# One decoder layer on one core: bias rows stored once and flipped by a product, projection weights issued directly behind x, x transposed before it is normalised

### What is the reference?

```python
a = rms_norm(h, g_attn[i])                      # x * rsqrt(mean(x*x) + 1e-6) * g
proj = a @ w_in[i]                              # 1024 x 3080: 6 groups of 512 columns, and 8 gate columns
fq, fk = rms_norm(heads(proj[fox q]), g_fox_q[i]), rms_norm(heads(proj[fox k]), g_fox_k[i])
logf = log_sigmoid(proj[fox gates] + b_f[i])
fox_out = fox_attention(fq, fk, fv, logf)       # 8 heads of 64, scores + cumsum(logf) differences, causal
dq, dk = rms_norm(...), rms_norm(...)           # 4 heads, each two maps of 64
bias = take(rel_table, t5_bucket(rel))          # one number for each head and each q - k
pr = softmax(s1 + bias) - lam * softmax(s2 + bias)
diff_out = rms_norm(pr @ v, g_subln[i]) * (1.0 - lam_init)
h = h + concat(fox_out, diff_out) @ w_out[i]
h = h + moe(rms_norm(h, g_mlp[i]), ...)         # top 4 of 32 experts; w1 1024 x 2048, w2 1024 x 1024 each
gate = sigmoid(rms_norm(h, g_ple[i]) @ w_ple_gate[i])
h = h + gate * (p[i] @ w_ple_proj[i])
```

### What was edited?

The bias rows are stored to DRAM once for each head. They are read back in 128 rows, each one element further on, so that they come in the reverse order of rows; PE multiplies them by an anti-diagonal matrix (`anti`, step `flip`), and ACT copies the product to `t5`. SyncE issues the 12 loads of projection weights directly behind x, without waiting for the small parameters. PE transposes x as it was loaded; the gain is applied to the columns as before, and each token's norm factor `rstd` is multiplied in later: into the squares and the scaling of q and k, into the copy of v, and into the gate logits. The product that makes the bias rows moves behind the gate columns, and the constants of the heads become the step `head` behind unit 0.

```diff
@@ -57,9 +57,9 @@
-ORDER = ([("proj", 0), ("cum", 0)]
+ORDER = ([("proj", 0), ("head", 0), ("cum", 0)]
          + [s for u in range(1, 5) for s in (("proj", u), ("qkT", u - 1))]
-         + [("proj", 5), ("sc", 0), ("sc", 1)]
+         + [("flip", 0), ("proj", 5), ("sc", 0), ("sc", 1)]
          + [("proj", 6), ("pt", 0), ("pt", 1), ("sc", 2), ("sc", 3)]
          + [("proj", 7), ("qkT", 6), ("pv", 0), ("pv", 1), ("pt", 2), ("pt", 3), ("sc", 4), ("sc", 5)]
          + [("proj", 8), ("qkT", 7), ("pv", 2), ("pv", 3), ("pt", 4), ("pt", 5), ("sc", 6), ("sc", 7)]
@@ -110,6 +110,7 @@
         junk = aT[:, :, :].rearrange("p k t -> p (k t)").rearrange("p (h n) -> p h n", h=TT)
         ident = sb("ident", [P, P])
         upper = sb("upper", [P, P])
+        anti = sb("anti", [P, P])
         ones = sb("ones", [P, P])
         gcols = sb("gcols", [P, 3 * KD])
         wf = sb("wf", [P, KD, FOX_HEADS])
@@ -158,6 +159,7 @@
         dqT, dkT = at(5152, 4, T), at(6176, 4, T)
         fv, dv = at(7200, TT, GROUP), at(8224, TT, GROUP)
         t5 = at(9248, DIFF_HEADS, T)
+        hankel = at(8224, DIFF_HEADS, T)
         fmask = at(10272, T)
         S = [at(10528, VROW), at(10912, VROW), at(0, VROW), at(VROW, VROW)]
         PT = [at(11296, VROW), at(11680, VROW)]
@@ -201,11 +203,11 @@
         GB = ctx.enter_context(nc.psum_tensor("tokens", [P, 512], F32))
         TB = ctx.enter_context(nc.psum_tensor("outputs", [P, 512], F32))
         B = Y + [H[:, 0:512], H[:, 512:1024], GB, TB]
-        skew = nc.dram_tensor("skew", (P, DIFF_HEADS * VROW), F32, kind="Internal").ap()
+        skew = nc.dram_tensor("skew", (DIFF_HEADS, VROW), F32, kind="Internal").ap()
         names = """consts_made mhalf_made gain_ones gain_scaled masked_bucket vec_loaded head_loaded wf_loaded router_loaded
-            gcols_T gcols_ready vrow_T vrow_ready skew_stored t5_loaded
+            gcols_T gcols_ready vrow_T vrow_ready skew_stored hankel_loaded flip_done t5_ready
             sums_ready mean_ready pow_done xn_ready xT_done xT_ready
             fT_done fT_copied f_done z_ready fe_ready logf_ready cum_done c_ready lam_ready lam_exp
             proj_done sq_ready qk_scaled v_copied qk_ready turned turned_copied
@@ -280,12 +282,6 @@
             for c in range(RING):
                 g, half = c // 2, c % 2
-
-                if c == 0:
-                    sp.wait_ge(s["vec_loaded"], 16 * 5)
-                if c == 2:
-                    sp.wait_ge(s["wf_loaded"], 16 * 2)
-                    sp.wait_ge(s["head_loaded"], 16 * 11)
                 src = rows(w_in[half * 512:(half + 1) * 512, GROUP_COL[g]:GROUP_COL[g] + GROUP])
                 sp.dma_start(ring[:, c, :].rearrange("p (k n) -> p k n", k=4), src).then_inc(win_loaded[c], 16)
             sp.dma_start(wide[:, :, :], rows(a["w_out"][0])).then_inc(s["wout_loaded"], 16)
@@ -351,10 +347,13 @@
             g.memset(ident[:, :], 0.0).then_inc(s["pool_turn"], 1)
             g.memset(ones[:, :], 1.0).then_inc(s["pool_turn"], 1)
             g.memset(fmask, 0.0).then_inc(s["pool_turn"], 1)
-            tn.n = 3
-            pool.wait_ge(s["pool_turn"], 3)
+            g.memset(anti[:, :], 0.0).then_inc(s["pool_turn"], 1)
+            tn.n = 4
+            pool.wait_ge(s["pool_turn"], 4)
             g.affine_select(out=ident[:, :], in_=ident[:, :], compare_op=ALU.not_equal, fill=1.0, base=0,
                             pattern=[[-1, P]], channel_multiplier=1).then_inc(s["consts_made"], 1)
+            g.affine_select(out=anti[:, :], in_=anti[:, :], compare_op=ALU.not_equal, fill=1.0, base=1 - P,
+                            pattern=[[1, P]], channel_multiplier=1).then_inc(s["consts_made"], 1)
             g.affine_select(out=upper[:, :], in_=ones[:, :], compare_op=ALU.is_ge, fill=0.0, base=0,
                             pattern=[[1, P]], channel_multiplier=-1).then_inc(s["consts_made"], 1)
             g.affine_select(out=fmask[:, P:T], in_=fmask[:, P:T], compare_op=ALU.is_ge, fill=NEG, base=0,
@@ -374,14 +373,11 @@
             pool.wait_ge(s["vrow_ready"], 1)
-            pool.dma_start(skew[:, :].rearrange("p (h n) -> h p n", h=DIFF_HEADS),
-                           spread(vrow[0:DIFF_HEADS, :], 1, P)).then_inc(s["skew_stored"], 16)
-            n = DIFF_HEADS * VROW
-            back = bass.AP(skew.tensor, skew.offset + P - 1, [[n - 1, P], [VROW, DIFF_HEADS], [1, T]])
+            pool.dma_start(skew[:, :], vrow[0:DIFF_HEADS, :]).then_inc(s["skew_stored"], 16)
+            pool.wait_ge(s["skew_stored"], 16)
+            pool.dma_start(hankel, bass.AP(skew.tensor, skew.offset, [[1, P], [VROW, DIFF_HEADS], [1, T]])) \
+                .then_inc(s["hankel_loaded"], 16)
             for step, i in ORDER:
-                if (step, i) == ("proj", 6):
-                    pool.wait_ge(s["skew_stored"], 16)
-                    pool.dma_start(t5, back).then_inc(s["t5_loaded"], 16)
                 if step == "proj" and i in QK_UNITS:
                     power(*pows["qk"][0])
                 if step == "pv" and i >= 8:
@@ -427,7 +423,7 @@
             for tt in range(TT):
                 act.wait_ge(x_loaded[tt], 16)
-                sums(tt, junk)
+                sums(tt, xn)
             act.wait_ge(s["gain_ones"], 1)
             for dst, name in ((gq66[0:HD], "g_fox_q"), (gk66[0:HD], "g_fox_k"), (gq2[0:HD], "g_diff_q"),
                               (gq2[HD:P], "g_diff_q"), (gk2[0:HD], "g_diff_k"), (gk2[HD:P], "g_diff_k"),
@@ -443,8 +439,6 @@
             act.wait_ge(s["z_ready"], 1)
             tn.link(c.activation(ze, zn, ACT.Exp))
-            act.wait_ge(s["lam_ready"], 1)
-            c.activation(lam[:, 2:4], lam[:, 0:2], ACT.Exp).then_inc(s["lam_exp"], 1)
             c.activation(ze, ze, ACT.Ln, bias=one).then_inc(s["fe_ready"], 1)
             def tr_copy(j, dst, src, scale):
@@ -452,16 +446,27 @@
                 c.activation(dst, src, ACT.Copy if isinstance(scale, float) else ACT.Identity,
                              scale=scale).then_inc(s["turned_copied"], 1)
-            act.wait_ge(s["gain_scaled"], 1)
             j = 0
             for step, i in ORDER:
                 if step == "proj":
                     act.wait_ge(s["proj_done"], i + 1)
+                    tok = rstd[:, i % 2:i % 2 + 1]
                     if i in QK_UNITS:
                         act.wait_ge(s["mean_ready"], powers_before[step, i])
-                        c.activation(sq, B[i % 2][:, :], ACT.Square).then_inc(s["sq_ready"], 1)
+                        act.wait_ge(s["pow_done"], TT)
+                        c.activation(sq, B[i % 2][:, :], ACT.Square, scale=tok).then_inc(s["sq_ready"], 1)
                     else:
-                        c.copy((fv if i < 6 else dv)[:, i % 2, :], B[i % 2][:, :]).then_inc(s["v_copied"], 1)
+                        c.activation((fv if i < 6 else dv)[:, i % 2, :], B[i % 2][:, :], ACT.Identity,
+                                     scale=tok).then_inc(s["v_copied"], 1)
+                elif step == "head":
+                    act.wait_ge(s["lam_ready"], 1)
+                    c.activation(lam[:, 2:4], lam[:, 0:2], ACT.Exp).then_inc(s["lam_exp"], 1)
+                    act.wait_ge(s["gain_scaled"], 1)
+                elif step == "flip":
+                    act.wait_ge(s["flip_done"], 1)
+                    for b in range(2):
+                        c.copy(t5[:, 2 * b:2 * b + 2, :].rearrange("p h t -> p (h t)"),
+                               B[2 + b][:, :]).then_inc(s["t5_ready"], 1)
                 elif step == "qkT":
                     tt = i % 2
                     if i < 4:
@@ -541,24 +546,26 @@
         @block.tensor
         def _(pe):
             mm, tr = nc.tensor.matmul, nc.tensor.transpose
-            pe.wait_ge(s["consts_made"], 2)
-            pe.wait_ge(s["vec_loaded"], 16 * 5)
-            tr(B[0][:, 0:3 * KD], grow[0:3 * KD, :], ident[0:3 * KD, 0:3 * KD]).then_inc(s["gcols_T"], 1)
-            pe.wait_ge(s["masked_bucket"], 1)
-            mm(B[7][0:DIFF_HEADS, 0:VROW], relb[0:BUCKETS + 1, :], bucket[0:BUCKETS + 1, :],
-               start=True, stop=True).then_inc(s["vrow_T"], 1)
-
-            def turn_x(k, tt, banks):
-
-                pe.wait_ge(s["xn_ready"], TT * k + tt + 1)
+            pe.wait_ge(s["consts_made"], 3)
+
+            def turn_rows(rows_of, tt, banks):
+
                 for b in range(2):
                     for m in range(4):
                         ins = tr(banks[2 * tt + b][:, m * P:(m + 1) * P],
-                                 xn[:, tt, (4 * b + m) * P:(4 * b + m + 1) * P], ident[:, :])
+                                 rows_of[:, tt, (4 * b + m) * P:(4 * b + m + 1) * P], ident[:, :])
                     ins.then_inc(s["xT_done"], 1)
+            def turn_x(k, tt, banks):
+                pe.wait_ge(s["xn_ready"], TT * (k - 1) + tt + 1)
+                turn_rows(xn, tt, banks)
+
             for tt in range(TT):
-                turn_x(0, tt, B[2:6])
+                pe.wait_ge(x_loaded[tt], 16)
```

(47 more changed lines are left out.)

### Where does the old version spend its time?

One profiled execution on the slowest core, in us unless ns is written; L12 is line 12 of the kernel. 1 busy time (PEld: TensorE's weight loads), 2 busy tenths in 40 slices (PEclk: granted clock), 3 DMA queues, 4 the chain that ended last, 5 costly groups with the idle time before them and its releaser, 6 DMA issues.

```text
span 1199.4 us, 13087 instructions
## 1 busy us (share of the span) xinstructions
PE 1097.4 (91%) x4957; PEld 456.2 (38%) x4957; DVE 209.0 (17%) x492; ACT 161.1 (13%) x316; POOL 27.6 (2%) x39
## 2 busy tenths in 40 slices
PE   7399978999999999999999998999999999999978
PEld 4156545443434343333333333343433333333334
DVE  2014335111111111111111112111111111111132
ACT  2033331001101010101010101010101010101010
POOL 1011020000000000000000000000000000000000
PEclk9699988999999999999999999999999999999999
DMA  7594304879999999999999999999999999999970
GB/s 207 155 402 168 141 13 175 331 278 414 417 418 418 418 418 418 418 418 417 418 418 418 417 418 418 416 417 418 418 418 418 418 417 418 417 418 417 418 305 35
DMA packets 86223, 429.38 MB, mean 358 GB/s; under 512 B 10648, under 2 KB 11217, under 8 KB 53405
## 3 DMA queue, kind: packets, MB, share of 16 engines
q1 hardware_dynamic: 81744, 427.45, 87.8%
q0 software_dynamic: 848, 1.32, 0.8%
q10 hardware_dynamic: 3612, 0.37, 0.2%
HBM read 427.27 MB, written 1.84 MB: 358 GB/s over the span
## 4 chain that ended last, share of the span: by engine, by line
PE 49%; DMA 26%; SPq 17%; issue 3%; DVE 3%; ACT 2%; ACTq 0%; POOL 0%; POOLq 0%; DVEq 0%
DMA ring<-in_w 23%; PE hidden L792 16%; PE outputs L831 10%; SPq L296 9%; SPq L299 7%; PE sum L600 6%; PE sum L730 4%; DMA ring<-in_w_in 3%; PE sum L585 2%; PE hidden L783 2%; PE tokens L722 2%; PE hidden L870 1%; ACT arena L530 1%; PE hidden L852 1%; PE tokens L870 1%
## 5 line engine op out<-in xcount | busy, mean ns | idle before, releaser
L792 PE MATMUL hidden<-ring,arena 128*64 128x512 f32 x2008 | 448.6, 595 | 26.1 <-DMA ring<-in_w 26.1
L792 PEld LDWEIGHTS hidden<-ring,arena 128*64 128x64 f32 x2008 | 138.9, 137 | 330.4 <-issue 249.5
L831 PE MATMUL outputs<-ring,arena 128*64 128x512 f32 x1024 | 226.8, 595 | 11.6 <-ACT arena L530 11.6
L1173 DVE TENSOR_SCALAR arena<-hidden 128x512 f32<-128x512 f32 x32 | 22.1, 691 | 741.2 <-PE hidden L792 741.2
L831 PEld LDWEIGHTS outputs<-ring,arena 128*64 128x64 f32 x1024 | 70.7, 137 | 145.3 <-issue 127.9
L600 PE MATMUL sum<-ring,aT 128*128 128x512 f32 x192 | 87.3, 609 | 18.9 <-DMA ring<-in_w_in 18.9
L525 ACT ACTIVATE arena<-arena 128x512 f32<-128x512 f32 x32 | 20.1, 629 | 509.7 <-DVE arena L1173 509.7
L722 PE MATMUL tokens<-arena,xn 128*128 128x128 f32 x544 | 71.0, 285 | 0.2
L722 PEld LDWEIGHTS tokens<-arena,xn 128*128 128x128 f32 x544 | 64.5, 195 | 17.1 <-issue 13.0
L730 PE MATMUL sum<-arena 128*128 128x512 f32 x136 | 62.9, 605 | 1.4 <-ACT arena L534 1.4
L783 PE MATMUL hidden<-arena 128*64 128x512 f32 x256 | 60.5, 593 | 1.6 <-DVE arena L1201 1.6
(11 more groups left out here) (238 smaller groups left out, 492.9 us busy)
## 6 DMA issues: line engine op xcount, KB each, us to landing
ring<-in_w SPq DMA_DIRECT2D x379, 1024.0 KB, 20.7
ring<-in_w_in SPq DMA_DIRECT2D x12, 1024.0 KB, 14.3
wide<-in_w_out SPq DMA_DIRECT2D x1, 4096.0 KB, 24.3
wide<-in_w SPq DMA_DIRECT2D x4, 1024.0 KB, 9.2
wide<-in_w_ple_gate SPq DMA_DIRECT2D x1, 4096.0 KB, 27.6
hres<-in_x SPq DMA_DIRECT2D x2, 512.0 KB, 4.7
aT<-in_w SPq DMA_DIRECT2D x1, 1024.0 KB, 7.3
arena<-in_w_ple_proj SPq DMA_DIRECT2D x1, 1024.0 KB, 5.0
```

The source lines that it names most:

```text
L792: ins = mm(H[u * SLOTS:(u + 1) * SLOTS, g * 512:(g + 1) * 512], xsel[:, k, i * SLOTS:(i + 1) * SLOTS], chunk(k, i)[:, c0:c0 + 512], start= ...
L831: ins = mm(TB[u * SLOTS:(u + 1) * SLOTS, :], hT[:, k % 4, (k // 4) * SLOTS:(k // 4 + 1) * SLOTS], chunk(c, i)[:, c0:c0 + 512], start=(k == ...
```

### How long did it take before?

| what | value |
| --- | --- |
| measured time, median of 3 | 1198.63 us |
| span of the profiled execution | 1199.4 us |
| PE busy | 1097.4 us (91%) |
| DVE, ACT, POOL busy | 209.0, 161.1, 27.6 us |
| 38 to 42 us | PE busy 0.00 us, granted clock 0.50, DMA share 0.25 at 34 GB/s |
| 42 to 46 us | PE busy 0.00 us, granted clock 0.50, DMA share 0.26 at 35 GB/s |
| 62 to 66 us | PE busy 4.00 us, granted clock 1.00, DMA share 1.05 at 384 GB/s |
| 220 to 240 us | PE busy 19.27 us, granted clock 1.00, DMA share 1.01 at 419 GB/s |

### What was predicted before the run?

PE was taken to set the pace once fed. Terms 18.9 + 2.8 + 2.0 - 1.7 = 22 us saved gave 1176.6 us; predicted 1177 us, range 1172 to 1184 us.

### What happened to the run time?

New time over old: 0.9912, so faster.

The changed kernel takes 1187.92 us (median of four, 1187.42 to 1188.97) against 1198.31 us for the kernel before beside it: a ratio of 0.9912, 95% interval 0.9897 to 0.9927. That is 10.4 us less, about half of what was forecast, and outside the range given.

A forecast was written before the change was run, and what follows sets the result against it.

The forecast's parts named there:

- The store holds up the weights: Between projection units 1 and 2: PE's 18.88 us wait for weights goes once the 768 KB bias store is 6 KB.
- 2.8 us for the slow clock: Projection unit 2: 9.69 us at clock 0.50 after the idle stretch, the next 6.87 us; 2.8 us more gained.
- 1.7 us for the flip: On PE: the flip adds two 128x512 products, each an eighth of a unit's 6.87 us, costing 1.7 us.
- PE comes to unit 0 about 2 us sooner: At the start: raw transposes need no norm factor, so gate product and unit 0 come about 2 us sooner.
- a possible loss of 1 to 4 us: At the start: small loads and store share engines with the weight stream; a stall of 1 to 4 us would stay.
- The gain should reach the end: Behind the projections: all hangs on PE's progress through the ring, expert stage keeps its order, so 1176.6 us at the end.
- the strongest rival: At the start: small loads pass behind 12 MB of weights, unit 0 some 26 us later, about 1203 us; slower 0.03.

The follow-up runs named there:

- the second run: The changed kernel with no edit, timed again in more rounds against the kernel before: 1186.96 us against 1198.18 us, ratio 0.9897.

### Why was the prediction wrong by half?

**The main cause.** The change does two opposite things. Storing the bias rows once takes away a wait of 18.88 us for projection weights and the slow unit behind it. With this part alone the kernel before took 1180.91 us against 1200.25 us, a gain of 19.3 us. Issuing the projection weights directly behind x gives a third of that back. The gate weights and the gate bias then land about 7 us later, and PE, which makes the eight gate columns (the gate product) ahead of unit 0, starts unit 0 about 7 us later: at 21.55 us, against 14.62 us when SyncE waits for these two loads. With SyncE's old waits put back into the changed kernel it took 1178.95 us, a ratio to the kernel before of 0.983, where the change as made has 0.991. So the measured 10.4 us are about 21 us won, about 7 us given back at unit 0, and some 3 to 4 us less in the rest of the kernel, whose cause is only partly known.

**"The store holds up the weights": right.** In the kernel before the store of 768 KB out of four partitions was under way for 35.5 us. From 30 to 46 us the DMA moved about 35 GB/s with a share of 0.25, and PE stood. With the store at 6 KB the DMA moves 380 to 390 GB/s from 34 to 42 us, and no wait on projection weights is left. A mean share of 0.25 is what four engines in sixteen give if no other moves anything. The Trainium skill, "DMA: Bandwidth & Descriptors", section "Why a DMA increments its semaphore by 16 and not by 1", says that a transfer runs on the largest number of engines up to 16 that divides the slowest dimension of both its patterns; that dimension was 4 here, and the trace's share agrees. That a weight load spreads over all sixteen and so waits for the slow four is argued from the share, and not shown engine by engine. No run stored the same bytes from more partitions.

**"2.8 us for the slow clock": right.** Unit 2 took 9.69 us behind the idle stretch, at a granted clock of 0.50 (1.2 GHz) at its start. It takes 6.87 us at 1.00 (2.4 GHz) in the changed kernel.

**"1.7 us for the flip": right.** The trace has 1.72 us.

**"PE comes to unit 0 about 2 us sooner": wrong, and the step that failed.** The prediction took the raw transposes at their gain, put the contention of the small loads with the stream of weights at nothing in its sum, and named it only as a possible loss of 1 to 4 us. The raw transposes are sized well. With the bias part and SyncE's old waits in both kernels, the last projection unit starts at 112.19 us with raw transposes and their new order, and at 114.37 us without, 2.2 us apart; and unit 0 starts at 14.91 us, 1.6 us sooner than before the change. But in the change as made unit 0 starts 5.0 us later than before, at 21.55 us instead of 16.53 us, a miss of 7 us. The gate weights are 1024 rows of 32 bytes and the gate bias 128 rows of 32 bytes. With the weights held back these two loads land 3.6 and 4.2 us after their issue; with the stream of weights running they need 10.6 and 11.4 us. The gate product therefore starts 2.7 us later than before, at 14.84 us. The Trainium skill, "DMA: Bandwidth & Descriptors", section "Queues, rings and completion order", says that each DMA engine takes turns between the queues that have work, a packet at a time; three times the landing time for small packets beside a full queue agrees with that, and no run here counts the turns.

**The clock once more.** Having stood 4.9 us, PE then ran the gate product slowly: 5.82 us for what took 3.66 us before. The instructions that read the gate weights, first before, then after the change (minimum, median and maximum ns, first and last start):

```profile
L566 PE MATMUL tokens<-aT,wf x32: 272/273/276, 12.1 to 15.5; 128*8 128x128 f32 x32
```

```profile
L573 PE MATMUL tokens<-aT,wf x32: 272/421/421, 14.8 to 20.4; 128*8 128x128 f32 x32
```

The stretches of the changed kernel, for the instructions of this line alone, give a granted clock of 1.00 throughout, which does not fit 421 ns:

```profile
18.00:19.00 1.00, 1.00 (x6) 0.69 (x5) 1.00 0.99 316
19.00:20.00 1.00, 1.00 (x10) 0.74 (x8) 1.00 0.90 279
```

PE goes from 6 to 10 instructions in a microsecond without a change in the column of the clock. The record of levels in that trace begins only at 19.3 us, and 1.00 stands where it has nothing. So the lengths decide: PE was at the low level (1.2 GHz) for most of the product, and reached the high one (2.4 GHz) at about 19 us. With the old waits the product takes 4.82 us, and its instructions turn from 421 to 273 ns on its way. Against that run the late start costs 5.6 us (14.84 us against 9.20 us) and the slower product 1.0 us.

**What shows that these two loads are the cost.** Letting SyncE wait for them alone, and for nothing else, started unit 0 at 14.62 us and gave 1178.29 us. Timed together with the change as made, on one chip, it was 8.8 us faster: 1178.2 us against 1186.96 us.

**"The gain should reach the end": nearly.** At the last projection unit the trace shows 15.0 us, at the last of the experts' first products 14.8 us (1128.62 us against 1143.44 us), so the expert stage hands the gain on. In the profiled execution of the change, the clock then fell once more in the gate stage at the end: its first product took 8.80 us instead of 7.11 us. That leaves 13.2 us between the two spans. The rest to the measured 10.4 us fits the kernel before: its spans ran from 1194.5 to 1200.2 us in eighteen executions on two chips, so that the profiled one with 1199.4 us was a long one. Whether late small loads also cost something behind the projections stays open. The changed kernel came out at a ratio of 0.9897 the second time, between 0.9875, which the 15.0 us alone would give, and the 0.9912 of the first time. The stretch from the last projection unit to the experts took 80.8 to 80.9 us with four falls of the clock to 0.50 in all three traces with the weights issued early and no wait, and 77.1 to 80.1 us with two or three falls in the five others; why is not shown.

**What the strongest rival got right.** The prediction's way to a slower kernel was the small loads stuck behind all the weights, 26 us. It named the right loads and the wrong size, because its mechanism was too strong: they did not land at about 39 us, behind all the weights, but at 13.6 and 14.8 us, in the middle of the stream, and unit 0 came 7 us late. This loss belonged in the sum and not only in the range.

**What early issue does by itself.** With SyncE's waits alone taken away and the large store kept, the kernel took 1194.36 us, ratio 0.9954. Enough weights had landed ahead of the store, and the wait for them was gone; instead PE stood 6.3 us for the head constants, which came late beside both the stream and the store. The two parts cure the same wait, so their gains do not add, and the costs of both stay.

### What carries over to other kernels?

When a stall is cured at its source, look at what else the change brings against the same stall: it can gain nothing more, and its price stays. Before a large stream is issued earlier, list the small loads that PE needs first, and charge them with what they take under a full stream, here 11 us instead of 4; one wait for those loads alone is enough to keep them ahead. Look for a DMA share that stays at a simple fraction, such as 0.25 here, and for the transfer that is under way with it: here making it small took the whole wait away.

### What did the hardware show unexpectedly?

- 768 KB stored from four partitions kept the DMA at 35 GB/s for some 16 us with weights pending. In the run with early issue alone the same stretch came a little later, and PE worked through it on weights that had landed.
- Loads of 32-byte rows took 3.6 to 4.2 us to land next to x alone, and 10.6 to 11.4 us (11.8 us in the second run) next to x and a full stream of weights at 320 to 380 GB/s.
- The stage between projections and experts took from 77.1 to 80.9 us in eight traces of kernels that all have it as it was, with two to four falls of the clock to 0.50, also between two executions of one kernel. Two falls went with 77 us, three with 80 us, and four with 81 us.
